# Attention of the second half with three pairs of score banks and one accumulator pair

## The diff under test

For the first three head pairs of the second half (tiles 76 to 147) banks 6 and 7 become a third pair of score banks, and scores are issued four tiles ahead of `pv` where they were three ahead. All windows use the accumulator pair 4 and 5, so each `pv` of a window waits for `attn_out` of the window before, and `recip` and `attn_out` come two tiles after the window's last tile everywhere. In `recip` the two logarithms stay, and one exponential over 128 partitions replaces two over 64; it signals once, so `attn_out` of either head waits for both.

```diff
--- before.py
+++ after.py
@@ -354,14 +354,21 @@
 
     def acc_bank(win):
 
-        return 4 if win < 16 or win >= 28 else 4 + 2 * (win % 2)
-
-    def single(q):
-
-        return q in WIN and (WIN[q] < 16 or WIN[q] >= 28)
+        return 4
 
 
     LAST = NG - 24
+    SCORE, HELD = {}, {}
+    user = {}
+    for q in range(NG):
+        SCORE[q] = (0, 2, 6)[(q - NHALF) % 3] if NHALF <= q < LAST else 2 * (q % 2)
+        if SCORE[q] in user:
+            HELD[q] = user[SCORE[q]]
+        user[SCORE[q]] = q
+
+    def scored_by(q):
+
+        return min(NG, q + (5 if NHALF - 1 <= q < LAST - 4 else 4))
     EARLY_WO = {LAST + 7 + 4 * tt + hf: (tt, hf) for tt in range(4) for hf in range(2)}
     EARLY_ADD = {LAST + 12 + 4 * tt: tt for tt in range(4)}
     EARLY_SQ = {LAST + 14 + 4 * tt: tt for tt in range(4)}
@@ -479,13 +486,13 @@
             hp = g["hp"]
             if q == NHALF:
                 pe.wait_ge(s_ev2, len(LATE))
-            if q >= 2:
-                pe.wait_ge(s_exp, q - 1)
+            if q in HELD:
+                pe.wait_ge(s_exp, HELD[q] + 1)
             for i, b in enumerate(g["blk"]):
 
                 for hh in range(2):
                     po = 64 * hh
-                    ins = pe.matmul(ps[:, 2 * (q % 2) + hh, 128 * i:128 * (i + 1)], lhsT=KT[po:po + 64, hp, b[0]],
+                    ins = pe.matmul(ps[:, SCORE[q] + hh, 128 * i:128 * (i + 1)], lhsT=KT[po:po + 64, hp, b[0]],
                                     rhs=CC[po:po + 64, hp, b[1]], start=True, stop=True)
             ins.then_inc(s_sc, 1)
 
@@ -508,10 +515,8 @@
                     pe.wait_ge(s_vb[n16][hp % 2][w % 4], 16 * VN[n16][w % 4] * (hp // 2 + 1))
                 if w % 4 == 0:
                     pe.wait_ge(s_ones, 6 if n16 == 0 else 9 if hp == 0 else 12)
-                if 0 < win <= 16 or win >= 29:
+                if win:
                     pe.wait_ge(s_norm, 2 * win)
-                elif win >= 18:
-                    pe.wait_ge(s_norm, 2 * (win - 1))
                 pe.wait_ge(s_mk, q)
 
 
@@ -550,13 +555,14 @@
             wo_part(w, tt, bank, 0)
             wo_part(w, tt, bank, 1)
 
-        LA = 3
-        for q in range(LA):
+        scored = 3
+        for q in range(scored):
             qk(q)
         begun = 1
         for q in range(NG):
-            if q + LA < NG:
-                qk(q + LA)
+            while scored < scored_by(q):
+                qk(scored)
+                scored += 1
             pv(q)
             while q < NHALF and begun < LQ[q]:
                 late(begun)
@@ -566,6 +572,7 @@
                 if hf == 0:
                     if tt == 0:
                         pe.wait_ge(s_norm, 56)
+                        pe.wait_ge(s_exp, LAST)
                     else:
                         pe.wait_ge(s_x1a, tt)
                 wo_part(0, tt, 6, hf)
@@ -803,7 +810,7 @@
                     act.wait_ge(s_acc, 2 * (WIN[old] + 1))
                 else:
                     act.wait_ge(s_pv, PVN[old] + 1)
-            act.activation(out=p_tile(q), in_=ps[:, 2 * (q % 2):2 * (q % 2) + 2, 0:128 * len(g["blk"])].rearrange(
+            act.activation(out=p_tile(q), in_=ps[:, SCORE[q]:SCORE[q] + 2, 0:128 * len(g["blk"])].rearrange(
                 "p a (b c) -> p a b c", c=128), func=AF.Exp, scale=0.125).then_inc(s_exp, 1)
 
         def recip(q):
@@ -815,16 +822,14 @@
                 dlo = 64 - 64 * hh
                 act.wait_ge(s_acc, 2 * win + hh + 1)
                 n = lnc.up(act.activation(out=r[dlo:dlo + 64, :], in_=ps[dlo:dlo + 64, acc_bank(win) + hh, :], func=AF.Ln))
-                act.wait_ge(lnc.sem, n)
-                act.activation(out=r[dlo:dlo + 64, :], in_=r[dlo:dlo + 64, :], func=AF.Exp, scale=-1.0).then_inc(s_rc, 1)
+            act.wait_ge(lnc.sem, n)
+            act.activation(out=r[:], in_=r[:], func=AF.Exp, scale=-1.0).then_inc(s_rc, 1)
 
         for q in range(NG + 3):
             if q < NG:
                 exp(q)
-
-            for lag in (2, 3):
-                if q - lag in WIN and (lag == 2) == single(q - lag):
-                    recip(q - lag)
+            if q - 2 in WIN:
+                recip(q - 2)
             if q in EARLY_SQ:
                 squares(0, 0, EARLY_SQ[q])
 
@@ -1035,9 +1040,9 @@
         def attn_out(q):
             win = WIN[q]
             hp, w = G[q]["hp"], G[q]["w"]
+            dve.wait_ge(s_rc, win + 1)
             for hh in range(2):
                 po = 64 * hh
-                dve.wait_ge(s_rc, 2 * win + hh + 1)
                 dve.tensor_tensor(out=CC[po:po + 64, hp, 512 * w:512 * (w + 1)], in0=ps[po:po + 64, acc_bank(win) + hh, :],
                                   in1=rc[win % 2][64 - po:128 - po, :], op=ALU.mult).then_inc(s_norm, 1)
 
@@ -1074,10 +1079,8 @@
         for q in range(NG + 3):
             if q < NG:
                 mask(q)
-
-            for lag in (2, 3):
-                if q - lag in WIN and (lag == 2) == single(q - lag):
-                    attn_out(q - lag)
+            if q - 2 in WIN:
+                attn_out(q - 2)
             if q in EARLY_ADD:
                 add1(0, EARLY_ADD[q], 6)
             if q in EARLY_AFF:
```

## The program it belongs to

```python
DILATIONS = ((128, 1), (512, 4), (2048, 16))

def _dilated_attention(q, k, v):
    outs, lses = [], []
    for window, dilation in DILATIONS:
        o, l = _dilated_branch(q, k, v, window, dilation)   # banded causal softmax over every d-th token
        outs.append(o)
        lses.append(l)
    wts = jax.nn.softmax(jnp.stack(lses, axis=0), axis=0)
    return jnp.einsum('cbsh,cbshd->bshd', wts, jnp.stack(outs, axis=0))
...
        mix = jnp.concatenate([attn, gm], axis=-1) @ w_o[i]
        x = _layernorm(ALPHA * x + mix, ln1_g[i], ln1_b[i])
```

## The kernel as it stood

| | before |
|---|---|
| time, runs | 2001.88 and 2271.49 us (median 2136.69) |
| time of the profiled execution | 2002.3 us |
| span of its slowest core | 2000.7 us |
| TensorE busy | 1842.0 us (92%) |
| VectorE busy | 1157.4 us (58%) |
| ScalarE busy | 893.7 us (45%) |

### Profiler output for the unedited kernel

How to read it: one execution, slowest core, us unless ns; L and a number is a source line. 1 busy time by engine, 2 the same in 40 slices (tenths; PEclk the granted TensorE clock), 3 DMA queues, 4 the chain that set the end, 5 groups by cost and what they waited for, 6 DMA issues and landing times.

```text
span 2000.7 us, 36306 instructions; the slowest of 8 cores (1977.2 to 2000.7 us)
## 1 busy us (share of the span) xinstructions
PE 1842.0 (92%) x11504; PEld 925.8 (46%) x11504; DVE 1157.4 (58%) x1542; ACT 893.7 (45%) x1608; POOL 241.1 (12%) x484
## 2 busy tenths in 40 slices
PE   5999999898788889999999999999999999999993
PEld 2344445554566554444444444444444444444441
DVE  4754545455444556467557648637737737846735
ACT  4422244344676655344335435525525516425522
POOL 1422211012211000001010010110100100100001
PEclk9999999999888989999999999999999999999997
DMA  9764152565766454556666565475574674664551
GB/s 261 125 99 64 43 119 55 92 106 66 127 106 114 164 165 121 178 181 206 189 190 205 171 215 178 148 254 143 187 266 136 186 245 134 205 216 158 153 179 43
DMA packets 207638, 309.81 MB, mean 155 GB/s; under 512 B 78112, under 2 KB 90656, under 8 KB 205984
## 3 DMA queue, kind: packets, MB, share of 16 engines
q1 hardware_dynamic: 195520, 273.20, 44.6%
q0 software_dynamic: 11104, 32.19, 11.8%
q10 hardware_dynamic: 832, 2.10, 0.4%
HBM read 318.22 MB, written 43.38 MB: 181 GB/s over the span
## 4 chain that ended last, share of the span: by engine, by line
PE 74%; DVE 6%; issue 6%; ACT 5%; DMA 4%; SPq 3%; POOL 0%; DVEq 0%; ACTq 0%; POOLq 0%
PE ps L612 25%; PE ps L623 15%; PE ps L403 7%; PE ps L588 5%; PE ps L544 5%; PE ps L488 4%; PE ps L399 4%; PE ps L532 4%; PE ps L522 3%; PE ps L577 2%; DMA wog<-tape 2%; SPq L1370 2%; DMA stage<-xT 1%; DVE x L1058 1%; PE ps L596 1%
## 5 line engine op out<-in xcount | busy, mean ns | idle before, releaser
L612 PE MATMUL ps<-CC,ring 128*128 128x512 bf16 x2816 | 632.6, 381 | 6.7 <-DVE gT L1167 3.0
L612 PEld LDWEIGHTS ps<-CC,ring 128*128 128x128 bf16 x2816 | 275.5, 98 | 334.3 <-issue 17.3
L623 PE MATMUL ps<-ring,gT 128*128 128x512 bf16 x1408 | 306.8, 379 | 1.0 <-DMA ring<-tape 0.8
L873 ACT ACTIVATE cacc<-cacc 128x512 f32<-128x512 f32 x176 | 110.9, 630 | 307.0 <-DVE cacc L1150 307.0
L1147 DVE SCALAR_TENSOR_TENSOR cacc<-abuf,cwb,cacc 128x512 f32<-128x512 f32 x176 | 132.0, 750 | 144.1 <-ACT cacc L866 143.8
L623 PEld LDWEIGHTS ps<-ring,gT 128*128 128x128 bf16 x1408 | 137.3, 98 | 167.9 <-issue 4.7
L787 ACT ACTIVATE junk<-x,mvr 128x1024 bf16<-128x1024 f32 x96 | 109.5, 1141 | 208.0 <-POOL mvr L1270 208.0
L863 ACT COPY abuf<-ps 128x512 f32<-128x512 f32 x176 | 102.5, 582 | 169.1 <-PE ps L612 169.1
L806 ACT ACTIVATE PT<-ps 128x1024 bf16<-128x1024 f32 (+1 forms) x124 | 123.1, 1009 | 93.8 <-PE ps L488 93.6
L1167 DVE TENSOR_TENSOR gT<-cacc,ps 128x512 bf16<-128x512 f32 x176 | 120.5, 685 | 71.8 <-ACT cacc L873 70.0
L1096 DVE SCALAR_TENSOR_TENSOR x<-x,ps 128x1024 f32<-128x1024 f32 x32 | 37.8, 1219 | 186.4 <-PE ps L623 186.4
(11 more groups left out here) (131 smaller groups left out, 2213.3 us busy)
## 6 DMA issues: line engine op xcount, KB each, us to landing
ring<-tape SPq DMA_DIRECT2D x648, 256.0 KB, 3.8
wog<-tape SPq DMA_DIRECT2D x112, 256.0 KB, 5.6
tape<-wch POOLq DMA_DIRECT2D x84, 256.0 KB, 18.9
x<-x SPq DMA_DIRECT2D x32, 512.0 KB, 4.2
out<-x SPq DMA_DIRECT2D x32, 512.0 KB, 3.9
stage<-xT SPq DMA_DIRECT2D x14, 512.0 KB, 11.1
VBb<-vscr SPq DMA_DIRECT2D x12, 512.0 KB, 20.6
vscr<-vst SPq DMA_DIRECT2D x32, 128.0 KB, 2.5
```

The costliest lines, as they stand in the source:

```text
L612: ins = pe.matmul(ps[:, 2 * half + f % 2, :], lhsT=ring[m % NR][:, 128 * kc:128 * (kc + 1)], rhs=CC[:, kc, 512 * w:512 * (w + 1)], start=( ...
L623: ins = pe.matmul(ps[:, down_bank(tt) + hf, :], lhsT=gT[:, f, 128 * tt:128 * (tt + 1)], rhs=ring[m % NR][:, 512 * hf:512 * (hf + 1)], star ...
```

## Measured

New time over old: 1.0114, so slower.

The changed kernel takes 2029.81 us (median of 11 runs, 2024.06 to 2039.64) against 2011.94 us (median of 10 runs) for the kernel before beside it: a ratio of 1.0114, 95% interval 1.0087 to 1.0141. It is slower by 1.1%, some 23 us.

What follows compares the result with a forecast made beforehand. The prediction took TensorE and its waits together, not ScalarE, to bound the kernel where the change acts. A 9 us charge and a 12 us credit summed to -3 us on 2002 us: 1999 us, range 1986 to 2013 us.

Steps and rivals of the forecast that it cites:

- the charge: Second half's first three head pairs: one accumulator pair adds a wait to nine windows, 9 x (10.15 - 9.12) = 9 us.
- the credit: Same head pairs: ScalarE's idle time behind late scores goes, four gaps near 1 us per head pair, 12 us in all.
- The length of the chain: Between two windows: logarithms, exponential and both multiplications stay near 3.5 us, though fusing takes 0.63 us from ScalarE.
- The bound: Where the change acts, 560 to 580 us: TensorE and its waits together bound the kernel, not ScalarE.
- The way it could end on the other side: New idle stretch in each window keeps TensorE at its lower level: window about 10.5 us, gaps stay, about 2015 us.

Runs made afterwards that it cites:

- the better sized filling: Changed kernel with scores repeated in TensorE's wait: a dilation-1 tile six times in the first two waits, the third wait's tile twice; ratio to before 1.0078.

## Review

### Why the prediction was wrong

It forecast 1999 us, with a range of 1986 to 2013 us: a charge of 9 us for waits behind the one accumulator pair, less a credit of 12 us for idle time of ScalarE that was to go. The change cost 1.1% (2029.81 us, ratio 1.0114). That the change stays within 2% came true; its direction did not. The step that failed by most is the charge, whose mechanism was right and whose size was 32 us; the credit was worth some 4 us at most.

**The main cause.** The change acts on three head pairs, each with eight tiles of dilation 16 and then four windows of 512 queries. An accumulator pair is the two PSUM banks, one for each head, in which the value matmuls of a window add up. With one such pair, TensorE can't start a window before the last one has been read out, and two logarithms, one exponential and two multiplications, 3.44 us, now stand between them. In the three head pairs TensorE waited nine times, 26.4 us, for VectorE's multiplications, where it had not waited at all. With the accumulator pair taken away alone, and the reciprocals moved to two tiles after the window with it, the kernel was slower by 1.38% with the same nine waits (25.9 us); with the reciprocals left out of those windows the waits fell to 6.7 us and the time returned to that of before (ratio 0.9988), a part of it in the tiles around the windows. The Trainium skill, page "Perfetto Trace Analysis", section "Optimizing Tensor Performance", says that independent matmul groups should rotate through different PSUM banks so that the read-out of one overlaps the matmuls of the next. The trace agrees: at the higher clock level a window took 7.32 us with two pairs, 9.81 us in the changed kernel with one, and 9.58 us with one pair as the only difference but for the moved reciprocals.

**The charge: right mechanism, mis-sized.** The prediction priced the added wait at 10.15 - 9.12 us for each of nine windows, the time of a window with one pair less that with two. Both terms were off. The 9.12 us came from one head pair of the slowest core; it held one window slowed to 10.3 us and the step from the third to the fourth window, which takes 9.2 us even undisturbed. Over eight cores the mean was 8.38 us, and 7.32 us in the first two steps at the higher clock level. The 10.15 us came from the end of the first half, whose windows have half as many dilation-16 value matmuls: at the higher level such a window took 8.6 us, where the changed kernel's took 9.81 to 10.15 us. The real mean was 11.94 us, as most of the steps lay in part at the lower level and the third is longer. So the charge was 9 x 3.56 = 32 us, not 9.

**The length of the chain: right.** It was put near 3.5 us with the fused exponential saving no latency; 3.45 us before and 3.44 us after were measured (median over windows and cores), and the fusion alone made no difference that can be told from none (ratio 0.9982, 0.9957 to 1.0007).

**The credit: the gaps closed, the time did not come.** Twelve microseconds were to come from ScalarE's gaps behind late scores; the one gap that was shown for it lies before a dilation-16 tile, not in a window. With the third pair of score banks ScalarE's waits for the scores of window tiles did fall, from 23.7 to 9.5 us on the slowest cores, but its waits before the logarithms grew from 4.2 to 52.1 us: after the wait every tile's value matmuls still have to run, so the scores were no longer what ended last. By the profiled executions, everything but the accumulator pair together returned about 4 us: a head pair's four windows took 42.6 us with the accumulator pair taken away alone and 41.9 us with the whole change, its eight dilation-16 tiles 13.9 and 13.1 us. The measured times don't tell the two apart (ratios 1.0138 and 1.0114, with intervals that overlap). ScalarE, idle 9.0 us in such four windows before, was idle 21.4 us after. Moving the reciprocals one tile later, so that one more exponential runs ahead, left the nine waits at 25.7 us.

**The bound.** The prediction called TensorE and its waits the bound, not ScalarE, from a stretch of 20 us at a granted clock of 0.68. Most of that stretch (560.0 to 573.2 us by ScalarE's exponentials) is dilation-16 tiles between two head pairs, not windows. In the windows at the higher level it was ScalarE: four exponentials and the reciprocals filled all but about 1 us of a 7.32 us window, and with the exponentials of the reciprocals fused alone, 0.63 us less of ScalarE's work, such a window took 6.8 to 6.9 us. So TensorE had slack that two accumulator pairs hid the reciprocal under, and one pair took that away.

**The way it could end on the other side.** The prediction said that the time would be about 2015 us if the new idle time in each window kept TensorE at its lower clock level, at 10.5 us for a window. The direction was right, the price was low (11.94 us), and the clock is the smaller part. On the slowest cores TensorE was idle 17.8 us longer in the three stretches of four windows and busy 8.9 us longer for about the same matmuls, at a granted clock near 0.76 in place of 0.85: about a third of the loss is matmuls at the lower level, two thirds is the wait (on the mean of the eight cores 9.8 and 20.3 us). The Trainium skill, page "TensorE: Matmul & The Clock Gate", section "HAM oscillation — how this bites in real kernels", tells of a kernel whose matmuls start at the lower clock again after each wait. The trace agrees: of the 72 waits for the accumulators on eight cores, 2.3 to 3.4 us long, 64 had a fall of the clock within 1.6 us before or after their end, and the higher level held through only 8 of the 48 first and second steps from window to window, and through 36 of 48 before. When TensorE repeated scores in the wait, the ratio to before was 1.0078 (1.0048 to 1.0108) with the better sized filling, which overlaps the changed kernel's interval, and no window at the higher level took under 9.8 us. How the two shares add up exactly stays open, as the filling covered only half of the wait and shortened only the second step of three.

### What to carry to other kernels

Before taking one of two accumulators away, write down the chain from the last matmul into it to its release, and charge it to every window that follows another, less the work that TensorE has left to do meanwhile: here 3.44 us of chain gave waits of 2.9 us on average (26.4 us in nine). A spare buffer upstream didn't pay it back here, because the engine that waited, TensorE, still had all its value matmuls to run after the wait. Price a period as a median over all cores and at one clock level, not from a few windows of the slowest core. Fusing two instructions shortened ScalarE's load by 0.63 us for each window, but not the chain (3.45 and 3.44 us), as both consumers then waited for the fused one.

### What the runs showed of the hardware

Waits of TensorE of 2.3 to 3.4 us were followed by a lower clock: the granted clock fell within 1.6 us before or after the end of 64 of the 72 such waits in the changed kernel's profiled execution. Over a head pair's windows on the slowest cores it was 0.75 to 0.77 of full speed, where it was 0.84 to 0.86 without these waits.

Score matmuls on tokens 16 apart are slow, and at the same pace on both clock levels: 40 took 5.01 us (125 ns each), and those of one block (two heads) followed those of the last by 235 to 256 ns while the clock was at 2.4 GHz and by 235 to 241 ns after it had fallen to 1.2 GHz. 48 on neighbouring tokens took 1.51 us at the higher level (31 ns each). Filling a wait with the former made a window 3 us longer. What limits them isn't shown.
